# Attention steps placed by a formula instead of by lists of slots, in a kernel of two transformer blocks

**Trace summary.** One profiled execution on the slowest core, in us unless ns is written; L12 is line 12 of the kernel. 1 busy time (PEld: TensorE's weight loads), 2 busy tenths in 40 slices (PEclk: granted clock), 3 DMA queues, 4 the chain that ended last, 5 costly groups with the idle time before them and its releaser, 6 DMA issues.

```text
span 1572.0 us, 23329 instructions
## 1 busy us (share of the span) xinstructions
PE 1561.2 (99%) x8030; PEld 1258.8 (80%) x8030; DVE 641.1 (41%) x1079; ACT 692.1 (44%) x1188; POOL 754.2 (48%) x577
## 2 busy tenths in 40 slices
PE   8999999999999999999999999999999999999999
PEld 7877777888888888888878887778888888888887
DVE  5344465244345544221477544542442122210234
ACT  5565554344444444332543645654353233322342
POOL 6632465554544454443578423333544444444441
PEclk9999999999999999999999999999999999999999
DMA  5422222322432333333332323222333333333331
GB/s 185 143 75 60 67 74 61 88 89 79 121 91 85 105 107 98 97 96 86 87 85 79 88 67 134 68 64 78 107 90 105 94 99 94 111 97 97 97 95 61
DMA packets 103352, 145.60 MB, mean 93 GB/s; under 512 B 11109, under 2 KB 57166, under 8 KB 103134
## 3 DMA queue, kind: packets, MB, share of 16 engines
q1 hardware_dynamic: 103102, 142.30, 30.9%
q10 hardware_dynamic: 160, 2.11, 0.3%
HBM read 142.24 MB, written 2.13 MB: 92 GB/s over the span
## 4 chain that ended last, share of the span: by engine, by line
PE 96%; DVE 1%; ACT 1%; DMA 1%; POOL 1%; issue 1%; SPq 0%; DVEq 0%; ACTq 0%
PE bank L1679 87%; PE bank L1587 2%; PE bank L1616 2%; PE bank L1604 2%; PE bank L1834 1%; POOL w_lo L683 1%; DMA xtok<-in_x 0%; PE bank L1665 0%; ACT L898 0%; PE bank L1857 0%; PE bank L1874 0%; ACT hE L1075 0%; PE bank L1810 0%; PE bank L1868 0%; PE bank L1895 0%
## 5 line engine op out<-in xcount | busy, mean ns | idle before, releaser
L683 POOL TENSOR_TENSOR w_lo<-w_raw,w_hi 128x512 fp32r<-128x512 f32 x516 | 696.8, 1359 | 777.7 <-ACT w_hi L891 777.2
L891 ACT ACTIVATE w_hi<-w_raw 128x512 fp32r<-128x512 f32 x516 | 319.9, 630 | 651.7 <-PE bank L1679 581.9
L1679 PE MATMUL bank<-h_hi,w_lo 128*128 128x512 f32 x1244 | 489.0, 393 | 0.0
L1679 PE MATMUL bank<-h_hi,w_hi 128*128 128x512 f32 x1244 | 484.4, 389 | 0.0
L1679 PE MATMUL bank<-h_lo,w_hi 128*128 128x512 f32 x1244 | 484.2, 389 | 0.0
L1679 PEld LDWEIGHTS bank<-h_hi,w_lo 128*128 128x128 f32 x1244 | 233.6, 188 | 51.3 <-issue 2.6
L1679 PEld LDWEIGHTS bank<-h_hi,w_hi 128*128 128x128 f32 x1244 | 233.5, 188 | 49.2
L1679 PEld LDWEIGHTS bank<-h_lo,w_hi 128*128 128x128 f32 x1244 | 233.7, 188 | 46.7
L1272 DVE TENSOR_TENSOR bank<-bank,rstd 128x512 f32<-128x512 f32 x88 | 60.1, 700 | 261.1 <-PE bank L1679 261.1
L1679 PE MATMUL bank<-g_hi,w_lo 128*128 128x512 f32 x352 | 137.0, 389 | 0.0
L1679 PE MATMUL bank<-g_hi,w_hi 128*128 128x512 f32 x352 | 136.9, 389 | 0.0
(11 more groups left out here) (296 smaller groups left out, 1769.6 us busy)
## 6 DMA issues: line engine op xcount, KB each, us to landing
w_raw<-in_w_in SPq DMA_DIRECT2D x168, 256.0 KB
w_raw<-in_w_ffn_up SPq DMA_DIRECT2D x88, 256.0 KB
w_raw<-in_w_ffn_down SPq DMA_DIRECT2D x88, 256.0 KB
w_raw<-in_w_ffn_gate SPq DMA_DIRECT2D x88, 128.0 KB
w_raw<-in_w_ffn_up SPq DMA_DIRECT2D x88, 128.0 KB
w_raw<-in_w_out SPq DMA_DIRECT2D x32, 256.0 KB
w_raw<-in_w_branch_a SPq DMA_DIRECT2D x16, 256.0 KB
w_raw<-in_w_branch_b SPq DMA_DIRECT2D x16, 256.0 KB
```

Source lines behind the costliest of these rows:

```text
L683: e.tensor_tensor(w_lo[:, pos % SPLIT_SLOTS, :], w_raw[:, pos % RAW_SLOTS, :], w_hi[:, pos % SPLIT_SLOTS, :].bitcast(F32), ALU.subtract).t ...
L891: e.activation(w_hi[:, pos % SPLIT_SLOTS, :], w_raw[:, r, :], ACT.Copy).then_inc(hi_full, 1)
L1679: mm = e.matmul(ps[banks + n][:, :], l, r, start=k == 0 and i == 0, stop=k == p.kc - 1 and i == 2)
```

**Starting point.**

| | before |
|---|---|
| median of 3 runs | 1574.45 us (1573.74 to 1575.76) |
| profiled execution, its own time | 1573.74 us |
| its span in the trace | 1572.0 us |
| TensorE matmul busy | 1561.2 us (99%), 8030 matmuls |
| weight loads, beside the matmuls | 1258.8 us (80%) |
| VectorE busy | 641.1 us (41%) |
| ScalarE busy | 692.1 us (44%) |
| GpSimd busy | 754.2 us (48%) |
| granted TensorE clock | 0.999 of full speed |
| chain that ended last | TensorE 96% |

**Task.**

```python
def first_block(x, ...):
    hn = rms_norm(x, norm1_g)
    proj = hn @ w_in                       # qA kA vA qB kB vB gateA gateB
    out_a = chunked_attention(qa, ka, va, q_norm_g, k_norm_g, rel_bias)   # 8 heads of 64: "A"
    out_b = stick_breaking_attention(qb, kb, vb)                          # 8 heads of 64: "B"
    mixed = sigmoid(gate_a) * (out_a @ w_branch_a) + sigmoid(gate_b) * (out_b @ w_branch_b)
    x = x + mixed @ w_out
    return x + conv_glu(rms_norm(x, norm2_g), w_ffn_up, ffn_conv_w, ffn_conv_b, w_ffn_down)

def second_block(x, p, ...):
    h = rms_norm_2(x, norm_mix_g)
    z = h @ w_in
    y_a = hgrn2_mixer(...)                                                # "H"
    y_b = forgetting_attention(q, k, v, f_logit, f_bias, q_gain, k_gain)  # 8 heads of 64: "F"
    merged = gate_a * (y_a @ w_branch_a) + gate_b * (y_b @ w_branch_b)
    x = x + merged @ w_out
    ...                                    # a gated feed-forward and a last gated product
```

**Patch.** The slots of the 15 steps of each attention, written out one by one before, come from a first and a last slot: each step gets room in proportion to 6, 9 or 8, by which of the three sets of query blocks it has (the last three steps 8 each), rounded down. The work of each step, and everything else in the schedule, stays.

```diff
-    def attention(kind, *slots):
-
-
-        assert len(slots) == STEPS + LAG + 1
-        return [(at, ("att", kind, i)) for i, at in enumerate(slots)]
+    def attention(kind, first, last):
+
+        room = [(6, 9, 8)[min(i, STEPS - 1) % PARTS] for i in range(STEPS + LAG + 1)]
+        return [(first + sum(room[:i]) * (last - first + 1) // sum(room), ("att", kind, i))
+                for i in range(len(room))]
...
-        + head_norms("qA", "kA", 9, 17, 3) + attention("A", 25, 26, 27, 28, 29, 31, 33, 34, 35, 37, 39, 41, 43, 44, 45)
-        + attention("B", 47, 48, 49, 51, 53, 56, 58, 60, 61, 64, 67, 69, 72, 74, 76)
+        + head_norms("qA", "kA", 9, 17, 3) + attention("A", 26, 52) + attention("B", 53, 85)
...
-        + attention("F", 48, 49, 51, 53, 55, 57, 60, 61, 63, 65, 66, 68, 72, 73, 75) + [(56, ("curve", "gateH", g)) for g in range(2)])
+        + attention("F", 48, 79) + [(56, ("curve", "gateH", g)) for g in range(2)])
```

**Forecast.** The prediction took TensorE to bound the kernel. Waits of 2.1, 1.7, 1.4 and 0.9 us at four places, with 0 to 1 us for B, were summed to +6.5 us on 1574.45: 1581 us, range 1576.5 to 1585.

**After the run.** Run time went up by 0.68%.

The changed kernel takes 1585.5 us (median of 4 runs, 1583.4 to 1587.0) beside 1574.4 us for the kernel before: a ratio of 1.0068, with a 95% interval of 1.0051 to 1.0086, so about 11 us slower. The forecast, 1581.0 us with a range to 1585, had the direction right and fell 4.5 us short; the measured time lies 0.5 us beyond the range. On another occasion the changed kernel took 1583.9 us beside 1573.6, a ratio of 1.0063 (1.0047 to 1.0080). The profiled execution took 1584.3 us, with a span of 1582.6 us.

A forecast was written before the change was run, and what follows sets the result against it.

The forecast's parts named there:

- the 6.5 us that were forecast: Whole kernel: the sum of the predicted new TensorE waits, +6.5 us on 1574.45.
- TensorE bounds the kernel, and nothing can be gained there: Where the change acts: TensorE's only matmul wait for another engine behind the start is 0.4 us; no work added or removed.
- Four steps directly ahead of a group's last slot: A 38, F 54, 58, 62: VectorE empties bank 0 late; TensorE waits about 1.7, 0.9, 1.4 and 2.1 us.
- The 1.7 of A: Slot A 38: wait of about 1.7 us, VectorE ending its copies at 155.5 after TensorE ended the step at 151.8.
- the 1023.14: Kernel before, two slots behind the step shown: TensorE returns only at 1023.14, after the first bank is free at 1022.4.
- The list of collisions: New places directly ahead of a group's last slot: A 38, F 54, 58 and 62, plus B's slot 54 at 0 to 1 us.
- B was given 0 to 1 us: B's slot 54: a wait of 0 to 1 us, since B masks without waiting for the transposes.
- The rival, by which the old, closely packed steps hid 7 us of waits: Old attention steps: wider spacing ends hidden waits, about 0.2 us for each of 36 steps; 1574 us, unchanged; chance 0.14.

**Why the slowdown was forecast and its size was not.**

**The cause of the outcome.** The formula spreads the attention steps evenly and pays no heed to the boundaries between weight groups. At six of the 45 places VectorE, which works in the schedule's order, is late with a PSUM bank that TensorE needs, and TensorE, 99% busy, has no slack to hide it: six gaps of 10.0 us in all, and in some executions 1.6 us more at half clock. With those six steps moved by one slot the time fell from 1585.5 to 1577.1 us; with three neighbours moved apart as well it was 1573.0, a ratio of 0.9996 to the kernel before. Beside the 6.5 us that were forecast stand 6.7 us of gaps at the four places foreseen, 3.3 at two that were not, and 1.6 for the clock: 11.6, where the medians give 11.1 and 10.3.

**TensorE bounds the kernel, and nothing can be gained there: right.** In the kernel before it waited 0.4 us for another engine behind the start, and no engine had more or less work after the change.

**Four steps directly ahead of a group's last slot (step 7 of A, steps 3, 5 and 7 of F) make TensorE wait for bank 0: right in place, and in size within 0.2 us each.** The forecast took the step's VectorE time from places where two or more slots followed it, and set it against one slot of 2.84 us. It gave 1.7, 0.9, 1.4 and 2.1 us; the gaps measured 1.9, 1.0, 1.5 and 2.3, since the profile's waits (1.72, 0.81, 1.35, 2.14) leave out 0.1 to 0.2 us of each gap. With these four moved and nothing else the kernel took 1578.5 us, 4.8 above the kernel before on that occasion and not 10.3 to 11.1. Two readings were loose, without effect. The 1.7 of A comes out if TensorE's next product, 151.55, is taken; with the end of the transposes, the 151.8 that it names, it is 1.5. And the 1023.14 at which it lets TensorE return is the start of step 8's scores in another bank; the next group's first product comes later still. That VectorE's queue holds an instruction back behind earlier ones is what the Trainium skill says in "PSUM — Partial Sum Buffer", section "Engine vs sequencer instructions" (a strict FIFO); the traces agree: behind F step 7 VectorE's taking of the first bank begins at 1031.10, just as the step's last copy ends, more than 3 us after TensorE had filled that bank (its last product for it began at 1027.33 and took 0.40 us).

**The list of collisions ended with these four, and B was given 0 to 1 us: wrong, the step that failed.** The forecast looked at one kind of bank only, the four that weight groups share. An attention step needs banks too: at step 12 TensorE begins with transposes in bank 6, which VectorE frees at the start of its own step 12, when it writes the low part of the last finished pair. For A and B the formula puts step 12 exactly behind a group's last slot (47 and 79), where VectorE first takes the group's banks: all four in 2.73 us at B, and at A two, the second filled only with the slot's last product. TensorE waited 1.50 and 1.44 us, gaps of 1.7 and 1.6 us for which the sum had no term, and the 0 to 1 us expected at B's second step did not show at all. With the bank freed one step earlier in VectorE's order, and every step left in place, both waits were gone and the kernel took 1581.7 us, 8.0 above the kernel before on that occasion. Steps 6 and 9 begin with such a write too, but the formula sets none of them behind a group's last slot; step 12 also has no scores that would come ahead of its transposes. The list was short in another way that cost nothing: slots 66 and 70, where steps 6 and 8 of B stand, are directly ahead of a last slot like 54, and no wait shows at any of the three.

**Nothing was set down for the clock: an omission of 1.6 us where it falls.** In both traces of the changed kernel the 2.1 us wait behind step 7 of F was followed by 3.4 us at a granted clock of 0.50; the products ran 0.43 us apart, not 0.23, and the slot's 12 took 4.50 us, not 2.90. It is not certain in every execution: the kernel with the bank freed early had that same wait and stayed at full clock behind it.

**The rival, by which the old, closely packed steps hid 7 us of waits and the time would stay at 1574: wrong.** Had the old, tight placement hidden 7 us of waits, the kernel without the new collisions would have been faster than the one before. It was the same, 1573.0 beside 1573.6 us (ratio 0.9986 to 1.0006). Close packing did matter the other way: two moves that put a step one slot behind its neighbour made waits of 0.95 and 0.57 us, and of 0.61 and 0.59.

**A name in the list of waits that misleads.** The wait of 1.35 us at slot 60, behind step 5 of F, is put down to GpSimd's low part of a weight. GpSimd's instruction ended at 1014.7, VectorE's taking of bank 0 at 1014.6, and TensorE went on at 1014.8. That instruction is the second of two low parts. With six steps moved, F step 5 from slot 58 to 57 among them, GpSimd's second low part began only at 1015.81, and TensorE began slot 60 at 1013.16 without a wait. So slot 60 doesn't need the second one, and the first had ended near 1013.4 in the changed kernel; what is left is VectorE's bank.

**What to carry to other kernels.**

Where one engine has no slack, a new order of the same work is judged by collisions and not by averages: for each moved piece, list every buffer or bank that the busy engine touches next, who frees it, and what stands ahead of that in the freeing engine's queue. The banks of the moved work count as much as those of the work around it: the two collisions that the forecast missed were of that kind. If an even spread is wanted, let the rule skip the places where such a list shows a collision (here six of 45), and go through the list again after each move: two of the six moves made new ones one slot behind a neighbour, though other pairs one slot apart, such as A 26 and 27, cost nothing. The other way is to change the order on the freeing engine so that the release comes first.

**What the runs showed of the hardware beyond what was expected.**

A wait of only 2.1 us on a TensorE that was 99% busy was followed, in both traces of the changed kernel, by 3.4 us at half clock; that added 1.6 us to a gap of 2.3. In the kernel with the bank freed early the same 2.14 us wait was followed by full clock. The Trainium skill, "TensorE: Matmul & The Clock Gate", Part 1, ties the granted clock to how busy TensorE was of late, and the traces agree in that each stretch at half clock in mid-kernel follows a wait of over 2 us. The reverse does not hold: the eight traces have eleven such waits in mid-kernel, and behind four of them the clock stayed full.

Where in the span the half clock falls differs: in the kernel before, and in four of the six experiments' traces, 3.4 us at half clock stand near 820 us, where TensorE had idled 2.4 us ahead of the small matmuls of the hierarchical part; in both traces of the changed kernel they stand behind F step 7 instead; in that with only F step 7 moved, nowhere in mid-kernel. What decides between them was not tried. The stretch of 40 us around that place, in the kernel before and then in the kernel after, with the granted clock (mean) behind GpSimd's busy time:

```profile
810.00:850.00 40.00, 37.56 (x526) 30.89 (x525) 29.23 (x33) 16.22 (x18) 33.01 (x16) 0.96 0.27 73
```

```profile
810.00:850.00 40.00, 36.86 (x572) 29.93 (x567) 31.36 (x33) 16.19 (x19) 31.12 (x16) 1.00 0.32 85
```

Near 820 us the half clock costs almost nothing in the end. The 128 small matmuls took 1.9 us there and 1.3 at full clock, and with the products behind them 1.3 us were lost. But where the clock was full, TensorE came early and waited 0.7 us for ScalarE's taking of `hv`, a gap of 0.9 us; this wait shows in the three traces that have full clock near 820 us, and in none of the others. From the first small matmul to the wait for `fk` it is 89.1 us in the kernel before and 89.3 in the kernel after. So the slower clock cost here what it took from TensorE's work, less the wait that it hid.
